# Gate of the first group's second FFN as tanh of half the value, with one more VectorE product, in place of silu

**Profile.** The page is one execution under the profiler, slowest core; times in us unless marked ns, Lnnn a source line. Parts: engine busy times, 40 slices in busy tenths (PEclk is TensorE's granted clock), DMA queues, the critical chain, the costliest instruction groups (busy, mean ns, idle before and its releaser), DMA issues. The chain is left out here.

```text
span 2819.5 us, 39320 instructions
## 1 busy us (share of the span) xinstructions
PE 2597.6 (92%) x15720; PEld 2230.2 (79%) x15720; DVE 1564.9 (56%) x2304; ACT 1171.1 (42%) x1848; POOL 1208.0 (43%) x1029
## 2 busy tenths in 40 slices
PE   7989999999999999999998986998878988999997
PEld 7989887888897788999987854545656668999997
DVE  2342576332584586635577388667995445543335
ACT  2111354343443444545344362443554754332333
POOL 2212455444455743434456664212222325454443
PEclk9989999999999999999999988999899998999998
DMA  3101222323313222222232313443111122222222
GB/s 126 43 31 45 90 82 83 96 91 98 96 61 111 83 76 68 74 71 70 88 126 90 112 44 124 126 130 121 51 42 58 49 81 90 78 87 91 83 92 82
DMA packets 96097, 235.45 MB, mean 84 GB/s; under 512 B 10442, under 2 KB 31498, under 8 KB 95530
## 3 DMA queue, kind: packets, MB, share of 16 engines
q1 hardware_dynamic: 85344, 210.95, 23.7%
q10 hardware_dynamic: 10570, 21.97, 2.2%
HBM read 219.43 MB, written 13.45 MB: 83 GB/s over the span
## 5 line engine op out<-in xcount | busy, mean ns | idle before, releaser
L1486 POOL TENSOR_TENSOR WL<-RAW,WH 128x1024 fp32r<-128x1024 f32 (+2 forms) x400 | 890.4, 2226 | 1496.9 <-ACT WH L1043 1496.3
L631 PE MATMUL PS<-XH,WH 128*128 128x272 f32 (+2 forms) x3312 | 1064.1, 331 | 36.6 <-DVE XL L1700 13.8
L632 PE MATMUL PS<-XL,WH 128*128 128x272 f32 (+2 forms) x3312 | 1046.8, 327 | 0.0
L634 PE MATMUL PS<-XH,WL 128*128 128x272 f32 (+2 forms) x3312 | 875.9, 327 | 0.0
L631 PEld LDWEIGHTS PS<-XH,WH 128*128 128x128 f32 x3312 | 632.7, 191 | 99.2 <-issue 36.4
L632 PEld LDWEIGHTS PS<-XL,WH 128*128 128x128 f32 x3312 | 632.1, 191 | 40.2 <-issue 1.0
L1043 ACT ACTIVATE WH<-RAW 128x1024 fp32r<-128x1024 f32 (+2 forms) x400 | 388.5, 971 | 645.7 <-DMA RAW<-in_slabs 627.1
L634 PEld LDWEIGHTS PS<-XH,WL 128*128 128x128 f32 x3312 | 562.4, 191 | 41.9
L631 PE MATMUL PS<-HH,WH 128*128 128x272 f32 (+1 forms) x880 | 265.1, 316 | 15.7 <-DVE HL L1890 14.0
L632 PE MATMUL PS<-HL,WH 128*128 128x272 f32 (+1 forms) x880 | 262.0, 312 | 0.0
L634 PE MATMUL PS<-HH,WL 128*128 128x272 f32 (+1 forms) x880 | 217.2, 312 | 0.0
(11 more groups left out here) (289 smaller groups left out, 3319.6 us busy)
## 6 DMA issues: line engine op xcount, KB each, us to landing
RAW<-in_slabs SPq DMA_DIRECT2D x272, 512.0 KB, 3.5
RAW<-in_slabs SPq DMA_DIRECT2D x96, 384.0 KB, 3.1
RAW<-in_slabs SPq DMA_DIRECT2D x32, 256.0 KB, 2.6
KP<-in_ck SPq DMA_DIRECT2D x32, 256.0 KB, 3.3
VP<-in_cv SPq DMA_DIRECT2D x32, 256.0 KB, 3.2
xb_rows<-spill ACTq DMA_DIRECT2D x8, 272.0 KB, 4.4
Z<-xb_rows ACTq DMA_DIRECT2D x1, 2176.0 KB, 9.6
out_o_y<-Z ACTq DMA_DIRECT2D x4, 544.0 KB, 2.8
```

The source lines that it names most:

```text
L631: pe.matmul(o, WH[n % 3][:, k, :], hi(k)[:, c], start=first, stop=False)
L632: pe.matmul(o, WH[n % 3][:, k, :], lo(k)[:, c], start=False, stop=False)
L634: mm = pe.matmul(o, WL[n % 3][:, k, :], hi(k)[:, c], start=False, stop=last)
L1486: pool.tensor_tensor(WL[n % 3][:, 0:kc, :], RAW[n % 3][:, 0:kc, :], WH[n % 3][:, 0:kc, :].bitcast(F32), ALU.subtract).then_inc(w_lo, 1)
```

**Timings so far.**

| | before |
|---|---|
| median of 3 runs | 2812.78 us (2812.42 to 2817.11) |
| profiled execution, its own time | 2821.22 us |
| profiled execution, span | 2819.5 us |
| PE busy | 2597.6 us, 92% |
| DVE busy | 1564.9 us, 56% |
| ACT busy | 1171.1 us, 42% |
| POOL busy | 1208.0 us, 43% |
| mean granted TensorE clock | 0.961 |

**Reference program.**

```python
def conv_ffn(x, hist, w_up, conv_w, conv_b, w_down):
    hu = x @ w_up
    ext = jnp.concatenate([hist, hu], axis=1)
    hc = causal_dwconv(ext, conv_w) + conv_b
    y = (jax.nn.silu(hc[..., :D_FF]) * hc[..., D_FF:]) @ w_down
    return y, ext[:, -(CONV_W - 1):]

def sparse_attend(q, ks, vs, idx, pos_q):
    logits = jnp.einsum('nthd,ntkhd->nthk', q, ks).astype(jnp.float32) * ATT_SCALE
    valid = (idx <= pos_q[None, :, None])[:, :, None, :]
    p = jax.nn.softmax(jnp.where(valid, logits, -jnp.inf), axis=-1).astype(q.dtype)
    return jnp.einsum('nthk,ntkhd->nthd', p, vs)
```

**Patch.** For `pz` 2 alone, ScalarE computes t = tanh(g/2) of the gate g into the buffer `hfA` instead of silu(g) in place, after a wait for the chunk before, whose rest part reads `hfA`. VectorE first forms v = (0.5 g) v in the value's buffer, and then h = (1 + t) v in `hfA`; this is g (1 + tanh(g/2)) / 2 times the value, which is silu(g) times the value. The other three passes keep silu.

```diff
+        gated = sem("ffn_gated")
...
                             if j == 1:
                                 act.wait_ge(conv_done, u + 2)
                                 w = EXTG[gr] - HIST
-                                act.activation(cv[0][:, 0:w], cv[0][:, 0:w], ACT.Silu).then_inc(silu_done, 1)
+                                if pz == 2:
+                                    act.wait_ge(h_lo, FC * pz + c)
+                                    act.activation(hfA[:, :], cv[0][:, 0:HALF], ACT.Tanh, scale=0.5).then_inc(silu_done, 1)
+                                else:
+                                    act.activation(cv[0][:, 0:w], cv[0][:, 0:w], ACT.Silu).then_inc(silu_done, 1)
...
             def hidden(pz, c):
 
                 cv, hf = ffn_place(pz)[1:3]
+                if pz == 2:
+                    dve.wait_ge(conv_done, 2 * FC * pz + 2 * c + 4)
+                    dve.scalar_tensor_tensor(cv[1][:, 0:HALF], cv[0][:, 0:HALF], 0.5, cv[1][:, 0:HALF], ALU.mult,
+                                             ALU.mult).then_inc(gated, 1)
+                    dve.wait_ge(gated, c + 1)
+                    dve.wait_ge(silu_done, FC * pz + c + 1)
+                    dve.scalar_tensor_tensor(hf[:, :], hf[:, :], 1.0, cv[1][:, 0:HALF], ALU.add, ALU.mult).then_inc(hmul, 1)
+                    return
```

**Outcome.** The kernel needs nearly the same time, 0.28% less.

| | before | after |
|---|---|---|
| median | 2814.64 us (2810.03 to 2817.84, 13 runs) | 2806.84 us (2802.95 to 2810.57, 13 runs) |
| ratio, 95% interval | | 0.9972 (0.9964 to 0.998) |
| profiled execution, span | 2819.5 us | 2808.9 us |
| DVE busy | 1564.9 us | 1577.2 us |
| ACT busy | 1171.1 us | 1121.5 us |

The kernel became faster by 7.8 us, 0.28%, and the interval of the ratio leaves no change out. The time lay in the range that was forecast, but the forecast itself was no change.

What follows compares the result with a forecast made beforehand. VectorE was taken to lead around block one and through block three, TensorE in block four. Terms of +5.5, +5.1, -6 and -4 us summed to +0.6 us, giving 2813.4 us, between 2804 and 2823 us.

Steps and rivals of the forecast that it cites:

- -10 us for the loads: Loads of silu and exp leaving ScalarE: -6 us counted in block three and -4 us in block four.
- the price of the product: Added VectorE products: four in block one at 1.4 us each, +5.5 us; six in block three at 0.85 us, +5.1 us.
- ScalarE is not the bound: Whole pass: 48.8 us of loads leave ScalarE, most of it free time.
- Block four, forecast -4 us: Block four, led by TensorE: gives back TensorE's idle time of about 0.7 us a chunk, -4 us.
- Block three, forecast about -1 us: Block three, led by VectorE: six products cost +5.1 us, loads ahead of exp give back -6 us.
- Block one, forecast +5.5 us: Block one, led by VectorE: no load gained, four products paid at 1.4 us each, +5.5 us.
- Block two, forecast nothing: Block two, held by the sample group's page loads and by TensorE: no effect expected.
- The case near 2803 us: Block four's chunks win a whole load and block one hides its products: near 2803 us; chance of faster 0.27.

**Why the forecast of no change was wrong.**

The change is made in one of four FFN passes, whose 22 chunks of 128 features run in blocks of 4, 6, 6 and 6; a chunk is a pair of up slabs (gate and value), and each block ends in eight down slabs.

The main cause of the 7.8 us is that silu and exp took turns on ScalarE and each turn needed a function load, while tanh and exp follow each other without one. For the gates and exponentials of this pass ScalarE made 38 loads of 1.283 us before, and one after. Four kernels separate the two terms, in us:

| | without the second product | with the second product |
|---|---|---|
| silu, loads there | 2815.4 (before) | 2818.75 |
| tanh, loads gone | 2801.9 | 2806.84 (after) |

The loads on the path are worth 13.5 us without the second product and 11.9 us with it, out of the 47.5 us that the 37 loads took. The second product costs 3.4 us (0.8 to 5.9 us) where the loads stay and 4.9 us where they are gone. (Tanh without the second product leaves out the factor g(1 + t)/2, and silu with it multiplies by too much; both serve for the time alone.) The forecast had -10 us for the loads, and that was nearly right; the step that failed is the price of the product, +10.6 us for ten of the 22, each charged in full as if VectorE had no wait to do it in.

- **ScalarE is not the bound, yet part of its time is on the path.** This held: of 47.5 us of loads that went, 11.9 us came back. ScalarE was 42% busy over the kernel before. A load counted where another engine stood waiting for what came behind it.
- **Block four, forecast -4 us, from TensorE's idle time of about 0.7 us a chunk.** Right in mechanism. In the kernel before, ScalarE empties a slab, loads silu's table, takes silu and only then copies the turned probabilities that TensorE needs:

```profile
2181.62 0.78 ACT L1186 ACTIVATE cvA<-PS,fpar 128x512 f32<-128x512 f32 x1
2182.41 1.28 ACT L1194 ACT_TABLE_LOAD   x1
2183.71 0.63 ACT L1194 ACTIVATE cvA<-cvA 128x512 f32<-128x512 f32 x1
2184.25 0.58 ACT L1283 ACTIVATE PTB<-PS 128x512 f32<-128x512 f32 x1
```

 In the kernel after (again ScalarE in order of time) the gate follows at once:

```profile
2177.39 0.78 ACT L1187 ACTIVATE cvA<-PS,fpar 128x512 f32<-128x512 f32 x1
2178.05 0.63 ACT L1197 ACTIVATE hfA<-cvA 128x512 f32<-128x512 f32 x1
2178.57 0.98 ACT L1288 ACTIVATE PTB<-PS 128x512 f32<-128x512 f32 x2
```

 A pair of up slabs went from 18.3 to 17.4 us, 0.9 us and not the 1.28 us of a load, because TensorE is then busy throughout: 0.7 us of it are its waits, and the rest is its modelled busy time. All six pairs gave that, 5.3 us together. With the new form in this block alone the kernel was 5.5 us faster.
- **Block three, forecast about -1 us, came out at -5.1 us; the price of the product was the term that was mis-sized.** The forecast took -6 us for the loads, and the block with its down slabs measures that: 196.0 us with silu in the new form, 190.0 us with tanh. It took +5.1 us for six products, at 0.85 us as their usual undisturbed length and all of it lengthening the stretch. In the trace before, 20 of the 22 products took 0.69 us and two, in block one, over 2.4 us; the 0.85 us is near the mean of these two kinds, and six products are 4.1 us. With silu's loads kept they lengthened the stretch by 0.9 us (195.1 us before, 196.0 us with the new form and silu), all of it in the up slabs, where kernels with the same code differ by 0.4 us. VectorE had waits in which to do them. Its waits in block three before (idle and its releaser in brackets):

```profile
2000.78 1.84 DVE L1776 SCALAR_TENSOR_TENSOR cvA<-extA,fpar,cvA 128x512 f32<-128x512 f32 x1 [2.15 <-ACT cvA L1186]
2022.38 1.84 DVE L1776 SCALAR_TENSOR_TENSOR cvA<-extA,fpar,cvA 128x512 f32<-128x512 f32 x1 [1.23 <-ACT cvA L1186]
2045.24 1.83 DVE L1776 SCALAR_TENSOR_TENSOR cvA<-extA,fpar,cvA 128x512 f32<-128x512 f32 x1 [2.22 <-ACT cvA L1186]
2067.12 1.30 DVE L1776 SCALAR_TENSOR_TENSOR cvA<-extA,fpar,cvA 128x512 f32<-128x512 f32 x1 [1.25 <-ACT cvA L1186]
```

 The same four with the second product and silu's loads kept:

```profile
2002.30 1.84 DVE L1781 SCALAR_TENSOR_TENSOR cvA<-extA,fpar,cvA 128x512 f32<-128x512 f32 x1 [1.73 <-ACT cvA L1187]
2024.02 1.83 DVE L1781 SCALAR_TENSOR_TENSOR cvA<-extA,fpar,cvA 128x512 f32<-128x512 f32 x1 [0.69 <-ACT cvA L1187]
2046.95 1.84 DVE L1781 SCALAR_TENSOR_TENSOR cvA<-extA,fpar,cvA 128x512 f32<-128x512 f32 x1 [1.63 <-ACT cvA L1187]
2068.86 1.28 DVE L1781 SCALAR_TENSOR_TENSOR cvA<-extA,fpar,cvA 128x512 f32<-128x512 f32 x1 [0.61 <-ACT cvA L1187]
```

 Together 6.85 us became 4.66 us: 2.2 us of the products fell into the waits, and VectorE's busy time over the block with its down slabs grew by only 3.3 us (178.6 to 181.8). In the changed kernel none of the four waits is left:

```profile
2001.53 1.83 DVE L1781 SCALAR_TENSOR_TENSOR cvA<-extA,fpar,cvA 128x512 f32<-128x512 f32 x1
...
2022.48 1.20 DVE L1781 SCALAR_TENSOR_TENSOR cvA<-extA,fpar,cvA 128x512 f32<-128x512 f32 x1
...
2043.07 1.13 DVE L1781 SCALAR_TENSOR_TENSOR cvA<-extA,fpar,cvA 128x512 f32<-128x512 f32 x1
...
2063.58 0.74 DVE L1781 SCALAR_TENSOR_TENSOR cvA<-extA,fpar,cvA 128x512 f32<-128x512 f32 x1
```

 The taps (the convolution's products) are also 1.9 us shorter together than the four before, a gain that the forecast did not name. In the kernel before each of them ends 0.55 us after a GpSimd operation beside it (the first tap at 2002.62, GpSimd's row below at 2002.07), and that one waits for ScalarE's copy of the slab, behind the exponentials and their load. How much of the gain came this way was not measured.

```profile
1999.67 2.40 POOL L1486 TENSOR_TENSOR WL<-RAW,WH 128x1024 fp32r<-128x1024 f32 x1 [13.02 <-ACT WH L1043]
```

 With tanh and no product block three and its down slabs took 186.8 us against 190.0 us, but 0.4 of these 3.2 us stand with five of the six products and 2.8 with one, so they are not the product's price alone. The forecast held the gain to VectorE's idle time and then charged the product in full beside it, as if none of that idle time could take the product.
- **Block one, forecast +5.5 us, was the larger miss.** The four products were taken at 1.4 us each and all on the path, with VectorE leading there. With the new form in these four chunks alone the kernel took 2815.12 us against 2815.38 us (ratio 0.9999, 0.999 to 1.0008). The work was sized about right: the products of the four chunks lengthened from 6.5 to 11.5 us. What failed is that it lies on the path. That VectorE leads was read from 1700 to 1740 us, mostly down slabs; three of the four products lie ahead of it, where VectorE was busy 33.0 and 34.4 of 40 us and TensorE 36.3 and 28.2, and through the up slabs VectorE waited 16.6 us for ScalarE's evacuations. The two windows (length, busy us of PE, PEld, DVE, ACT and POOL with instructions, clock, DMA share, GB/s):

```profile
1620.00:1660.00 40.00, 36.28 (x157) 23.41 (x158) 33.03 (x33) 33.08 (x41) 33.58 (x20) 0.91 0.20 65
1660.00:1700.00 40.00, 28.16 (x120) 16.73 (x118) 34.43 (x48) 18.88 (x23) 23.09 (x19) 0.87 0.06 20
```

 VectorE in block one, before, in order of time:

```profile
1634.35 2.42 DVE L1902 TENSOR_TENSOR hfA<-cvA,cvA 128x512 f32<-128x512 f32 x1
1640.33 0.76 DVE L1776 SCALAR_TENSOR_TENSOR cvA<-extA,fpar,cvA 128x512 f32<-128x512 f32 x1 [3.56 <-ACT cvA L1186]
...
1654.31 2.73 DVE L1902 TENSOR_TENSOR hfA<-cvA,cvA 128x512 f32<-128x512 f32 x1
```

 and after:

```profile
1633.22 2.49 DVE L1902 SCALAR_TENSOR_TENSOR cvA<-cvA,cvA 128x512 f32<-128x512 f32 x1
1635.75 2.79 DVE L1906 SCALAR_TENSOR_TENSOR hfA<-hfA,cvA 128x512 f32<-128x512 f32 x1
1639.39 0.76 DVE L1781 SCALAR_TENSOR_TENSOR cvA<-extA,fpar,cvA 128x512 f32<-128x512 f32 x1 [0.85 <-ACT cvA L1187]
...
1653.31 2.78 DVE L1902 SCALAR_TENSOR_TENSOR cvA<-cvA,cvA 128x512 f32<-128x512 f32 x1
1656.12 0.69 DVE L1906 SCALAR_TENSOR_TENSOR hfA<-hfA,cvA 128x512 f32<-128x512 f32 x1
```

 The first chunk's product went into a wait, which shrank from 3.56 to 0.85 us. In the second chunk the new product took the long slot of 2.78 us and the one behind it fell from 2.73 to 0.69 us, so it added 0.7 us and not two long ones.
- **Block two, forecast nothing.** It measured +1.7 us, within the 2.3 us by which kernels with the code of before differ there; whether the change costs anything in it stays open.
- **The sum.** The terms were +5.5 in block one, +5.1 and -6 in block three and -4 in block four, +0.6 us together. The rows of the two executions give +0.8 in block one, +1.7 in block two, -5.1 in block three and -5.3 in block four, -7.9 us. That this comes so near to the -7.8 us of the medians is partly luck, as blocks one and two vary by over 2 us and the two executions lie 10.6 us apart, the rest of it outside these blocks. The case near 2803 us that the forecast also named rested on two reasons that came true in part, that block one hides its products and block four wins more; its own terms add up to 2804.2 us.

**What to carry to other kernels.**

Look for two functions of ScalarE that take turns on one path: each turn costs a load on either side, and a form whose function needs no load beside the other can be worth an extra product on VectorE, here 11.9 us against 4.9. Price added work on an engine by the waits that it has left in the very stretch where the work falls, and read who leads from that stretch and not from the one behind it. Two kernels, one with the cost alone and one with the gain alone, separate the terms that a single time hides; single traces did not resolve terms of 1 to 3 us in stretches that vary by as much.

**What the runs showed of the hardware.**

- A function load is 1.283 us in every row, and a switch costs little more: in block four before, the load starts 0.01 us after the evacuation ends (2181.62 + 0.78), and silu starts 1.30 us after the load. From the start of the evacuation to the start of the gate it is 2.09 us there and 0.66 us in the kernel after (2177.39 to 2178.05), where the two overlap a little, so a switch took 1.43 us. The Trainium skill, "ScalarE: Activation LUTs", section "What ACT_TABLE_LOAD costs", has the same 1283 ns for the load and adds about 1380 ns of drain. Together that would be 2.66 us, which these rows do not bear out; the measured 1.43 us decides.
- A 128x512 operation on VectorE with two operands took 0.69 us or up to 2.79 us, by what GpSimd did beside it. GpSimd in block one after, in order of time:

```profile
1632.79 2.38 POOL L1549 TENSOR_TENSOR SC<-SC,R 128x896 f32<-128x896 f32 x1
1635.12 2.87 POOL L1491 TENSOR_TENSOR WL<-RAW,WH 128x1024 fp32r<-128x1024 f32 x1
```

 The two long products (1633.22 to 1635.71, 1635.75 to 1638.54) each last until 0.54 to 0.55 us after one of these ends (1635.17, 1637.99). The Trainium skill, "SBUF — State Buffer", section "SBUF: two separate sides", tells of a port pair that VectorE, with two SBUF inputs, and GpSimd share by an exclusive lock held for a whole instruction. These rows agree. So the mean of a like operation, 1.035 us, is a poor price for a further one: it fits no single place, and what the added one costs depends on whether it takes a long slot from the next.
